# A one-layer diffusion step: attention and the scan's inputs among the input products, an earlier fourth gather, and row sums on two engines

### What is the reference?

```
mod  = silu(cond) @ w_ada + b_ada                     # 6 x 1024, for context and for latent tokens
h    = rmsnorm(x) * (1 + sc_a) + sh_a
z    = h @ w_in                                       # 768 attention + 1920 RWKV columns
q, k = rmsnorm per head (64), rotated; attention: context on 128 own keys, latent on 128 cached + 256 own
zs   = z + mu_prev*(prev - z) + mu_next*(next - z)    # RWKV columns: r, k, v, decay, rate, gate
decay = exp(-0.606531 * sigmoid(w0 + tanh(dw) @ decay_w2)); a = sigmoid(a0 + da @ iclr_a2)
kk   = unit(k * k_k) per head; b = kk * a; k_eff = k * (1 + (a - 1) * k_a)
S    = S * decay - (S kk) b^T + v k_eff^T ; o = S r   # per token, two directions, 8 heads
x    = x + gt_a * rmsnorm(concat(attention, groupnorm(o) ...) @ w_out)
routed = sum over the 6 best of 64 experts (two products of 1024 x 256, one of 256 x 1024), + a shared expert
y    = x + gt_f * rmsnorm(routed + shared)
```

### What does the change do?

**Order.** The queries, keys and values are now the first six products, then the three low-rank inputs, the 16 small products, the other RWKV tiles. Norms and rotations of q and k stand between products 6 and 13. Attention is cut into ten steps (`at_step`: two of four heads with one key tile, eight of two heads with three) and each step's instructions are laid around one wide product, from product 25 on, on all three engines. Products, gate products and value transposes take turns in three banks (5 to 7, `TURN`) instead of six; attention has banks 1 to 4. After the last product: VectorE's shift of it, two of the four pairs of rM, then the bonus.

**Scan inputs.** VectorE makes running sums of the sigmoid (`sums`) and ScalarE two exponentials of 387 columns each (`decays`) instead of VectorE's running products and reciprocals. GpSimd's cosine products are new (five); rM's other half goes to VectorE. The norm of the scan's k has its own root and reciprocal (`norm_scale(5)`).

**Modulation.** From the ninth on, the modulation weights go through three buffers instead of six.

**Lists.** The memset of the fourth token buffer and `gather(3)` stand before the 18 list scatters, `scatter(0)` right behind them.

**End.** VectorE adds columns 0 to 639, TensorE (by products with the identity, into PSUM) columns 640 to 1023; ScalarE takes two square sums; `Gf` is loaded behind the last expert weights; each output goes in two parts; GpSimd reads the overflow flag before it waits for the last scatters.

The old loops for norms, rotations and the six groups are gone on all engines; of the lines that replace them these carry the argument:

```diff
+TURN = [("z", i) for i in range(30)] + [
+    ("n", 0), ("z", 30), ("h", 5), ("h", 6), ("z", 31), ("h", 7), ("h", 8), ("z", 32), ("g", 0), ("z", 33),
+    ("g", 1), ("g", 2), ("z", 34), ("v", 0), ("z", 35), ("v", 1), ("v", 2), ("z", 36)]
+TURN_BANK = {key: 5 + n % 3 for n, key in enumerate(TURN)}
+
...
+def at_step(n):
+
+    if n < 2:
+        return 0, n, range(4), 1, slice(2 * n, 2 * n + 2)
+    qt, kv, hp = 1 + (n - 2) // 4, (n - 2) // 2 % 2, n % 2
+    return qt, kv, (2 * hp, 2 * hp + 1), 3, slice(2 * kv + hp, 2 * kv + hp + 1)
...
-        ring = [ar(R3 + 2048 * i, 2048) for i in range(NRING)]
+        ring = [ar(R3 + 2048 * (k % NRING if k < KC else k % 3), 2048) for k in range(3 * KC)]
...
-                if k >= NRING:
+                if k >= KC:
+                    sp.wait_ge(sem("ada_in"), k - 2)
+                elif k >= NRING:
...
+            sp.wait_ge(sem("dn_ps"), STEP_OF[LOADS[E_N - NSLOT][0]] + 1)
+            for s in range(2):
+                sp.dma_start(Gf[:, s, :], mod_d[s, 5 * D:6 * D].partition_broadcast(P)).then_inc(sem("d_mb"), 16)
...
+            for j in range(5):
+                pool.wait_ge(sem("rp_ps"), j + 1)
+                pool.tensor_tensor(raw[:, j, :], raw[:, j, :], erl("cos"), ALU.mult).then_inc(sem("cosm"), 1)
             store_mod(1)
+            pool.wait_ge(sem("ei"), 8)
+            pool.wait_ge(sem("z_act"), I_K)
+            pool.wait_ge(sem("ada_in"), 3 * KC)
+            for dj in range(8):
+                e, iv = Ebuf[:, dj], Ibuf[:, dj]
+                by(pool, bM[:, dj, :], aic[:, dj, :], iv[:, :, 1:P + 1] if dj < 4 else e[:, :, 0:P]
+                   ).then_inc(sem("pm"), 1)
             store_mod(2)
...
+            pool.wait_ge(sem("pm"), 8)
+            for j in range(4):
+                pool.wait_ge(sem("hb_ev"), 6 + j)
...
+                    pool.tensor_tensor(bM[:, dj, :], bM[:, dj, :], kkb[:, j, :], ALU.mult)
+                    ins = by(pool, aM[:, dj, :], kkb[:, j, :], e[:, :, 0:P] if d == 0 else iv[:, :, 1:P + 1])
+            ins.then_inc(sem("pm"), 1)
+            pool.wait_ge(sem("attn"), 1)
+            pool.wait_ge(sem("d_out"), 32)
+            for j in range(2):
+                pool.wait_ge(sem("z_dve"), 12 + j)
+                for d in range(2):
+                    dj = 4 * d + j
+                    e, iv = Ebuf[:, dj], Ibuf[:, dj]
                     ins = by(pool, rM[:, dj, :], zs[:, j, :], e[:, :, 1:P + 1] if d == 0 else iv[:, :, 0:P])
...
             pool.wait_ge(sem("route"), 4)
+            pool.memset(xg[3], 0.0).then_inc(sem("zero"), 1)
+            pool.wait_ge(sem("zero"), 7)
+            gather(3)
...
+            scatter(0)
             pool.wait_ge(sem("d_list"), 16 * (TT * TOP_K + 1))
             pool.dma_start(lists, list_d[0:OVER].rearrange("(p u) w -> p u w", p=P)).then_inc(sem("d_list"), 16)
-            pool.wait_ge(sem("zero"), 9)
-            gather(3)
-            scatter(0)
...
+            def decays(dj):
+                act.wait_ge(sem("cs"), dj + 1)
+                act.activation(Ebuf[:, dj], Ibuf[:, dj], ACT.Exp, scale=-DECAY_SCALE)
+                act.activation(Ibuf[:, dj], Ibuf[:, dj], ACT.Exp, scale=DECAY_SCALE).then_inc(sem("ei"), 1)
...
+            exponents(5)
+            decays(7)
+            norm_root(TURN_BANK["n", 0], 4)
+            z(30)
+            probs_t(5)
+
+            exponents(6)
+            z(31)
+            probs_t(6)
+
+            exponents(7)
+            z(32)
...
+            act.wait_ge(sem("at_ev"), N_AT)
+            act.activation(attnT.rearrange("p a t -> p (a t)"), qr.rearrange("p a t -> p (a t)"), ACT.Copy
+                           ).then_inc(sem("attn"), 1)
+            z(36)
...
+                act.wait_ge(sem("rows_ps"), t + 1)
+                act.wait_ge(sem("xsq"), TT + 2 * t)
+                act.activation(fscr[:, PV], ps[:, t, 0:D - 640], ACT.Square, accum_out=sst[:, t:t + 1]
+                               ).then_inc(sem("xsq"), 1)
+                act.wait_ge(sem("xsq"), TT + 2 * t + 1)
+                own(act.activation(bst[:, t:t + 1], sst[:, t:t + 1], ACT.Identity, scale=1.0 / D, bias=cst("eps")))
...
+            def sums(dj):
+                e, iv = Ebuf[:, dj], Ibuf[:, dj]
+                dve.wait_ge(sem("z_act"), I_LORA + dj + 1)
+                own(dve.memset(e[:, :, 0:1], 0.0))
+                for b in range(3):
+                    own(dve.tensor_tensor_scan(e[:, b, 1:P + 1], e[:, b, 1:P + 1], zero, 0.0, ALU.add, ALU.add))
+                own(dve.tensor_copy(rc[:, 3 * dj:3 * dj + 3], e[:, :, 64]))
+                tell(dve.tensor_tensor(iv, e, wide(rc[:, 3 * dj:3 * dj + 3], P + 1), ALU.subtract), "cs")
...
+            maxima(3)
+            attended(2)
+            sums(5)
+            weights(3)
+            sums(6)
+            shift(28)
...
+            maxima(5)
+            attended(4)
+            mod(2)
+            weights(5)
+            edges()
+            norm_scale(5)
+            shift(30)
...
+            maxima(7)
+            attended(6)
+            unit_k(7, TURN_BANK["h", 7])
+            unit_k(8, TURN_BANK["h", 8])
+            weights(7)
+            prep(0)
+            shift(32)
...
+            shift(36)
+            dve.wait_ge(sem("attn"), 1)
+            dve.wait_ge(sem("d_out"), 32)
+            for j in range(2, 4):
+                for d in range(2):
+                    dj = 4 * d + j
+                    e, iv = Ebuf[:, dj], Ibuf[:, dj]
+                    ins = by(dve, rM[:, dj, :], zs[:, j, :], e[:, :, 1:P + 1] if d == 0 else iv[:, :, 0:P])
+            tell(ins, "prep")
+            for j in range(4):
+                tell(dve.scalar_tensor_tensor(out=zs[:, 4 + j, :], in0=zs[:, 4 + j, :], scalar=cc(C_RK + j),
                                               in1=zs[:, j, :], op0=ALU.mult, op1=ALU.mult), "prep")
...
+            total(0, range(TOP_K))
+            total(1, range(3))
             dve.wait_ge(sem("d_mb"), 144 + 32)
             final(0)
-            total(2)
+            total(1, range(3, TOP_K))
+            total(2, range(TOP_K))
             final(1)
...
+            def turn(key):
+                n = TURN.index(key)
+                if n >= 3:
+                    name, value = turn_read(TURN[n - 3])
+                    pe.wait_ge(sem(name), value)
+                return ps[:, TURN_BANK[key], :]
...
+            for i in range(7):
+                z(i)
+            ada(8)
+            pe.wait_ge(sem("sq"), 5)
+            norms(ps[:, 1, :], sqA, 0)
+            z(7)
+            ada(9)
+            pe.wait_ge(sem("nrm"), 3)
+            for j in range(5):
+                if j >= 3:
+                    pe.wait_ge(sem("hb_ev"), j - 2)
+                spread(j, ps[:, 2 + j % 3, :])
+            z(8)
+            ada(10)
...
+            values(1)
+            z(27)
+            probs_t(2)
+            scores(3)
+            ada(18)
+            ada(19)
...
+            values(9)
+            z(35)
+            values_t(1)
+            values_t(2)
+
+            z(36)
+            pe.wait_ge(sem("pm"), 9)
...
+            pe.wait_ge(sem("ya"), N_STEP)
+            for t in range(TT):
+                mm(ps[:, t, 0:D - 640], ident, ysh[:, t, PV], True, False)
+                for k in range(TOP_K):
+                    pe.wait_ge(sem(f"d_big{2 * t + 2 * k // TOP_K}"), 16 * (3 * KC // NRING + 1))
+                    ins = mm(ps[:, t, 0:D - 640], ident, yk[t][:, k * D + 640:(k + 1) * D], False, k == TOP_K - 1)
+                ins.then_inc(sem("rows_ps"), 1)
...
```

716 lines of the change are left out of this document (432 added, 284 removed).

### Where does the old version spend its time?

The page is one execution under the profiler, slowest core; times in us unless marked ns, Lnnn a source line. Parts: engine busy times, 40 slices in busy tenths (PEclk is TensorE's granted clock), DMA queues, the critical chain, the costliest instruction groups (busy, mean ns, idle before and its releaser), DMA issues. The chain is left out here.

```text
span 1187.2 us, 16692 instructions
## 1 busy us (share of the span) xinstructions
PE 970.4 (82%) x6687; PEld 524.9 (44%) x6687; DVE 386.8 (33%) x783; ACT 221.4 (19%) x445; POOL 167.8 (14%) x172
## 2 busy tenths in 40 slices
PE   5799998456999999999969979696978887878820
PEld 1455453134898888455433434242323333333300
DVE  0332396785454544455211101010111111101137
ACT  2212411323314131230101111010111111111101
POOL 0000000820105000001611111111101011111000
PEclk9899997769999868998989989898989988989875
DMA  9972610000032201742679999999999999999545
GB/s 374 397 293 87 233 36 1 5 0 1 4 114 81 75 3 49 289 158 107 238 274 367 422 425 423 419 419 390 416 373 413 380 381 389 394 397 374 197 186 233
DMA packets 48462, 291.32 MB, mean 245 GB/s; under 512 B 13504, under 2 KB 14160, under 8 KB 27760
## 3 DMA queue, kind: packets, MB, share of 16 engines
q1 hardware_dynamic: 36528, 270.72, 56.9%
q0 software_dynamic: 11856, 19.52, 4.4%
HBM read 287.64 MB, written 24.00 MB: 263 GB/s over the span
## 5 line engine op out<-in xcount | busy, mean ns | idle before, releaser
L1430 PE MATMUL ps<-arena 64*64 64x32 f32 (+9 forms) x5568 | 782.7, 385 | 98.7 <-DMA arena<-in_w 74.3
L1430 PEld LDWEIGHTS ps<-arena 64*64 64x64 f32 (+3 forms) x5568 | 392.8, 165 | 432.3 <-issue 353.7
L1255 DVE TENSOR_TENSOR arena<-arena,ps 128x256 f32<-128x256 f32 x41 | 17.3, 421 | 365.6 <-ACT arena L887 365.6
L1433 PE MATMUL ps<-const,arena 128*128 128x128 f32 x553 | 100.8, 317 | 42.0 <-DVE arena L1106 28.9
L1433 PEld LDWEIGHTS ps<-const,arena 128*128 128x128 f32 x553 | 75.4, 181 | 99.8 <-issue 75.3
L887 ACT ACTIVATE arena<-ps 128x256 f32<-128x256 f32 x41 | 15.7, 384 | 351.8 <-PE ps L1430 351.8
L622 POOL DMA_INDIRECT expert_rows<-modrow,arena x19 | 19.0, 1002 | 228.2 <-DVE modrow L1273 228.2
L622 POOL DMA_INDIRECT expert_rows<-arena x19 | 19.1, 1007 | 226.8 <-DVE arena L1273 207.9
L1022 DVE SCALAR_TENSOR_TENSOR arena<-ps,col,arena 128x127 f32<-128x127 f32 (+1 forms) x60 | 25.0, 416 | 61.6 <-ACT arena L717 60.0
L1430 PE MATMUL ps<-arena,small 128*32 128x512 f32 x192 | 29.4, 696 | 14.6 <-DMA arena<-in_w_ada 14.6
L576 POOL TENSOR_TENSOR arena<-arena,const 128x512 f32<-128x512 f32 x12 | 15.0, 1274 | 126.1 <-ACT arena L798 126.1
(11 more groups left out here) (224 smaller groups left out, 601.8 us busy)
## 6 DMA issues: line engine op xcount, KB each, us to landing
arena<-in_w SPq DMA_DIRECT2D x64, 2048.0 KB, 28.1
arena<-in_wd SPq DMA_DIRECT2D x64, 1024.0 KB, 28.7
arena<-in_w_ada SPq DMA_DIRECT2D x24, 1024.0 KB, 10.5
arena<-expert_rows SPq DMA_DIRECT2D x6, 1536.0 KB, 17.4
arena<-in_w_in SPq DMA_DIRECT2D x3, 2560.0 KB, 21.8
arena<-mod_scratch SPq DMA_DIRECT2D x8, 512.0 KB, 8.9
arena<-in_w_in SPq DMA_DIRECT2D x1, 3072.0 KB, 25.8
arena<-in_w_out SPq DMA_DIRECT2D x1, 2048.0 KB, 9.6
```

The lines of the kernel that those rows point to most:

```text
L1255: dve.tensor_tensor(hid[n % 2], sgl[n % 2], ps[:, 2 + n % 2, FF:2 * FF], ALU.mult).then_inc(sem("hid"), 1)
L1430: return pe.matmul(out, lhsT, rhs, start=start, stop=stop, skip_group_check=True)
L1433: return pe.transpose(out, in_, ident[0:n, 0:n])
```

### What were the times without the change?

| | us |
|---|---|
| runs shown | 1185.87, 1187.16, 1174.51; median 1185.87 |
| the profiled execution | 1189.08 |
| its span in the profile | 1187.2 |
| mean granted TensorE clock | 0.895 of full speed |
| busy: PE, PEld, DVE, ACT, POOL | 970.4, 524.9, 386.8, 221.4, 167.8 |

### What happened to the run time?

Run time went down by 4.2%.

Four runs of the changed kernel took 1127.3, 1133.1, 1143.1 and 1144.0 us, median 1138.1; the kernel before took 1186.5 (1174.5 to 1191.1). The ratio is 0.958, 95% interval 0.953 to 0.962. The forecast was 1124, range 1108 to 1148.

The account below looks back on a forecast made before the run. Bounds by stretch: TensorE's input products, attention's engine-to-engine chain, the experts' weight transfers, VectorE at the end. Gains of 51.7 + 3.5 + 6.5 = 61.7 us took 1189.1 to 1127.4, as a median 1124; range 1108 to 1148.

Parts of the forecast that it names:

- the ledger: TensorE's work from 37.8 us to the scan's products: 139.7 products and modulation, 44 attention, 11.3 waits, ending at 232.8.
- attention's matmuls: Attention, spreads, rotations and short matmuls among the input products: 44 us at full clock, bounds 40 and 62.
- The waits: TensorE's waits ahead of the scan, walked step by step through VectorE's lists: 9.8 us, plus 1.5 for hand-overs.
- VectorE late by 7.4: At the scan's start VectorE takes up the first tile 7.4 us after TensorE, not 1.1, and wins 1.6 back.
- the sum's 61.7: Whole kernel: gains of 51.7 before the scan, 3.5 at the gather and 6.5 at the end, 61.7 us together.
- Part 2: Fourth gather moved ahead of the list scatters: its 10.29 us wait goes, a later one appears; gain 3.5 us.
- Part 3: Kernel's end: VectorE sums 640 of 1024 columns, TensorE the rest; gain 6.5 us, bounds 3 and 7.5.
- Rival 1: GpSimd's locks and queues ahead of the scan cost another 12 to 20 us on TensorE: 1140; chance 0.20.
- Rival 2: Fewer waits, hidden hand-overs and earlier transfers closing later gaps: gain 70 to 75, 1112 us; chance 0.09.
- Rival 3: Expert stream doesn't move with the scan, or interleaving leaves TensorE as long as before: within 1%; chance 0.03.
- Rival 4: Ring of three banks makes late wide products wait for their step's whole chain: 25 us slower, 1211; chance 0.05.
- The signs: TensorE over 90% busy from 38 to 230 us at clock 1.0, first scan product at 225 to 240, waits at 33, 34, 36.

Follow-up runs that it names:

- e12: e11 with the rotations in one piece again, no low-rank products between them; median 1116.6 us, 0.944 of the kernel before.
- e4: Changed kernel with VectorE's lists reordered in step 5 and key preparations cut into halves in steps 7 to 10; median 1133.1 us, ratio 0.955.
- e6: Changed kernel without GpSimd's 24 products for aM and bM, zeros stored instead; one run, 1140.2 us.
- e9: The changed kernel run again with nothing edited, for a second profile; median 1138.4 us, 0.957 of the kernel before.
- e1: Changed kernel with the fourth gather and first unit's scatter behind the list scatters again; median 1144.4 us, ratio 0.964 to the kernel before.
- e2: Changed kernel with its end undone: VectorE sums all 1024 columns, as in the kernel before; median 1146.0 us, ratio 0.969.
- e5: Changed kernel with the nine spreads of the norms over 128 rows instead of 18; median 1126.5 us, ratio 0.953 to the kernel before.
- e10: Changed kernel with reordered lists and scan start, 128-row spreads, low-rank products between rotations, 512 end columns on TensorE; median 1129.7 us, ratio 0.951.
- e11: e10 with matmuls that compute nothing placed in TensorE's waits of the scan; median 1125.4 us, 0.949 of the kernel before.

### Why was the forecast right, and where it was short?

- **The term that was too small** is the ledger's "attention's matmuls, at the full clock, since TensorE comes to them busy: 44". TensorE's work from 38 to 241 us is 193.0, against 139.7 + 44 = 183.7. e12 does it in 187.2 at a clock of 0.99. So 3.5 us are small matmuls that I undercounted, and 5.8 are, nearly all, the clock. "At the full clock, since TensorE comes to them busy" is what did not hold. The bound of 62 covered the 53.3 that it came to; the value of 44 did not.
- **The waits** were 9.9 us in all, walked as 9.8 + 1.5. The reason (VectorE's lists, GpSimd beside them) is shown by e4 and e6 for the three waits of step 5 and steps 7 and 8.
- **VectorE late by 7.4**: measured 7.2 in both profiles of the changed kernel. That it "wins 1.6 back" came true in one of them. From its first tile to the transposes it was 10.7 us in the kernel before, 9.1 in e9, and 14.0 in the first profile, where the fall behind the waits of 1.68 and 2.09 us is four times as long. From the last input product to the transposes that makes 16.3 and 21.2 us, with 16.5 forecast; in e12, without the waits, 13.9. So the step was right, and what it put at nothing is the clock behind the two waits.
- These make the 12.9 us: 5.8 + 3.5 - 1.4 (waits) + 0.3 (a later start) on the ledger, and 4.7 behind it. The 4.7 and part of the 5.8 are of that one execution: in e9 the transposes stand 5.6 us earlier.
- **The 8 us back** in the profiled pair are a longer fall of the clock in the scan's last block in the one profile of before. They are luck of the pair, and so is the sum's 61.7. Median against median it is 48.4 us of gain, 13 short. That is near the 12.9 us missing ahead of the scan, but where the unprofiled runs lose their time no run shows.
- **Part 2**: 3.5 in the pair of profiles, as forecast; 4.1 and 6.1 by e1. **Part 3**: 7.2 in the pair, 6.8 by e2, forecast 6.5.
- **The rivals.** Rival 1's time (1140) came nearest to the median, but its mechanism did not: the locks make 5.5 us of waits and 7.8 in all (e6), most of which the walk had, and no 12 to 20 more. Rival 2 (1112) did not come, and none of the changed kernel's ten runs was under 1127. Rival 3 fell: the experts' loads moved with the scan. Rival 4 fell: the three banks made 1 to 2 us waits, not 6.
- **The signs.** TensorE was busy 95% of the time, as named; the clock was not at 1.0. The scan's first product came at 241, just outside 225 to 240. The waits for banks stood at products 34 and 36, as named, the other two at the second spreads and at the transposes of step 8. The wait for the fifth gather appeared, and the experts' stream kept its rate (381 GB/s, before 377).

### What carries over to other kernels?

When work is moved so that TensorE is always busy, price what is left at both levels of its clock. What a wait brought here was anything from nothing to several times its own length: behind one of 2.19 us there were 17 and 20 us at half speed, behind the pair of 1.68 and 2.09 us 3.4 to 13.7, behind the one of 2.37 us none (e5) to 6.9, behind a single one of 1.72 us none. Half of such a stretch is lost. Take away the waits that stand ahead of long TensorE stretches first, and check each new order for the wait that it makes. And judge a part by anchors between its own first and last instruction: with runs of one kernel 10 to 20 us apart, one pair of profiles can agree with a forecast for the wrong reason.

### What did the runs show that I had not expected?

- The same 3,400 matmuls of the scan took 160.1 and 177.5 us in two executions of one kernel; over all profiles 160 to 180, with the difference in stretches of up to 27 us at 1.2 GHz, the long ones behind waits of 1.1 to 1.9 us. Why the same wait is followed by a fall in one run and not in another is open: no run here holds the moment of the wait and moves nothing else.
- Five spreads on 18 rows, with no idle time ahead of them, had a fall in them or right behind in seven of nine profiles; over 128 rows in none of four.
- Three waits of 0.75, 0.91 and 0.22 us between the rotations brought no fall in any of the eleven profiles that have them; the one of 2.19 us that replaced them cost 10 us (e10, e11).
- In e6 GpSimd only stored zeros, and VectorE's two weight operations beside it (at 194.81) still took 1.20 us, against 0.75 alone. The Trainium skill, SBUF — State Buffer, section "SBUF: two separate sides", has the lock also for VectorE's two-port modes with one input; the rows agree, as they do for the doubled 1.19 above.
